# Hidden rows of two blocks of each later expert turned on VectorE instead of TensorE, with the next expert's rows fetched earlier

### Which function is being tuned?

```python
def swiglu(h, w_gate_up, w_down):
    g, u = jnp.split(h @ w_gate_up, 2, axis=-1)
    return (jax.nn.silu(g) * u) @ w_down

def moe_ffn(h, router, w_gate_up, w_down):
    ...
    for e in range(N_EXPERTS):          # 8
        out = out + combine[:, e:e + 1].astype(t.dtype) * swiglu(t, w_gate_up[e], w_down[e])
```

### Which lines change?

In blocks 0 and 5 of experts 1 to 7 VectorE turns `hnE` into `hTE` in on-chip memory, as twelve 32x128 squares in groups of three between the next block's low cuts; TensorE only waits for `hnE`. ScalarE and VectorE split `hTE` one cut later than they split the PSUM copy in the other blocks. The next expert's slots are taken and its rows fetched after block 1 instead of in block 2, `next_dispatch` stands ahead of block 1's product, and the rows are turned four squares a block in blocks 2 to 4 instead of three in blocks 2 to 5.

```diff
--- before.py
+++ after.py
@@ -267,6 +267,7 @@
         hn = carve(NT * FB, NT, FB)
         hT = carve(4096, 2, SEQ)
         silE, hnE = carve(0, EB)[0:CAP], carve(NT * FB, EB)[0:CAP]
+        hTE = carve(4096, 4, CAP)
         hhiE, hloE = (h[:, :, :].rearrange("p a s -> p (a s)").rearrange("p (c s) -> p c s", s=P)[:, :, 0:CAP]
                       for h in (hhi, hlo))
 
@@ -487,6 +488,10 @@
             m = expert_item(i, b, q)
             return m, (E0 + m) % SLOTS, (ECUT + m) % CUTS
 
+        def vector_turns(i, b):
+
+            return b in (0, 5) and not is_first(i)
+
         def k_gain(g, k):
 
             if g == "b" or (g == "head" and k >= avw // P):
@@ -812,10 +817,10 @@
                 act.wait_ge(S(f"slot_full{h}"), upto(i, EXPERT_FILLS, BASE_FILLS[h] + 32 * (m // SLOTS + 1)))
                 nc.scalar.activation(whi[:, j, :], ring[:, h * SLOT:(h + 1) * SLOT], ACT.Copy).then_inc(S("highs"), 1)
 
-            def hidden_high(n):
+            def hidden_high(n, by_vector=False):
 
                 act.wait_ge(S("h_turned"), n)
-                nc.scalar.activation(hhiE, PS[:, 3, 0:4 * CAP].rearrange("p (c s) -> p c s", c=4), ACT.Copy).then_inc(S("h_high"), 1)
+                nc.scalar.activation(hhiE, hTE if by_vector else PS[:, 3, 0:4 * CAP].rearrange("p (c s) -> p c s", c=4), ACT.Copy).then_inc(S("h_high"), 1)
 
             def expert(i, last=False):
                 first = is_first(i)
@@ -825,10 +830,14 @@
                         expert_hi(i, 0, 1)
                     if b > 0 or not first:
                         expert_hi(i, b, 2)
+                    turned = b > 0 and vector_turns(i, b - 1)
+                    if (b > 0 or not first) and not turned:
                         hidden_high(i * NBE + (NB + b))
                     if b == 1 and not first:
                         y_out()
                     expert_hi(i, b, 3)
+                    if turned:
+                        hidden_high(i * NBE + (NB + b), by_vector=True)
                     if b > 0 or not first:
                         expert_hi(i, b, 4)
                         expert_hi(i, b, 5)
@@ -1812,7 +1821,9 @@
                     elif not first:
                         pe.wait_ge(S("h_low"), i * NBE + NB)
                         expert_down(i, 0, NBE - 1)
-                    if b > 0 or not first:
+                    if vector_turns(i, b):
+                        pe.wait_ge(S("h_ready"), i * NBE + (NB + b + 1))
+                    elif b > 0 or not first:
                         turn_expert(i * NBE + (NB + b + 1))
 
             expert(0)
@@ -1918,10 +1929,20 @@
                 v.tensor_tensor(wlo[:, j, :], ring[:, h * SLOT:(h + 1) * SLOT], whi[:, j, :].bitcast(F32),
                                 ALU.subtract).then_inc(S("lows"), 1)
 
-            def hidden_low(n):
+            def turn_hidden(n, squares):
+
+                dve.wait_ge(S("h_ready"), n)
+                for k in squares:
+                    r, q = divmod(k, 4)
+                    done = v.transpose(hTE[32 * q:32 * q + 32, :, 32 * r:32 * r + 32],
+                                       hnE[32 * r:32 * r + 32].rearrange("p (c q f) -> p c q f", c=4, q=4)[:, :, q, :])
+                if k == CAP // 8 - 1:
+                    done.then_inc(S("h_turned"), 1)
+
+            def hidden_low(n, by_vector=False):
 
                 dve.wait_ge(S("h_high"), n)
-                v.tensor_tensor(hloE, PS[:, 3, 0:4 * CAP].rearrange("p (c s) -> p c s", c=4), hhiE.bitcast(F32),
+                v.tensor_tensor(hloE, hTE if by_vector else PS[:, 3, 0:4 * CAP].rearrange("p (c s) -> p c s", c=4), hhiE.bitcast(F32),
                                 ALU.subtract).then_inc(S("h_low"), 1)
 
             def gates():
@@ -2005,32 +2026,48 @@
                         expert_lo(i, 0, 1)
                     if b > 0 or not first:
                         expert_lo(i, b, 2)
+                    turned = b > 0 and vector_turns(i, b - 1)
+                    if turned:
+                        turn_hidden(i * NBE + (NB + b), range(9, 12))
+                    elif b > 0 or not first:
                         hidden_low(i * NBE + (NB + b))
                     expert_lo(i, b, 3)
-                    if b == 2 and not first and not last:
-                        dve.wait_ge(S("fetching"), i)
-                        next_slots(i)
+                    if turned:
+                        hidden_low(i * NBE + (NB + b), by_vector=True)
                     if b > 0 or not first:
                         expert_lo(i, b, 4)
                         expert_lo(i, b, 5)
                     else:
                         expert_lo(i, 1, 0)
+                    if b == 1 and not first and not last:
+                        next_dispatch(i, last)
                     dve.wait_ge(S("silu"), i * NBE + (NB + b + 1))
                     v.tensor_tensor(hnE, PS[0:CAP, expert_bank(i, b) + 1, :], silE, ALU.mult).then_inc(S("h_ready"), 1)
                     if first and b == 2:
                         gates()
-                    if b == (6 if first else 4 if last else 1):
+                    if b == (6 if first else 4 if last else NBE):
                         next_dispatch(i, last)
+                    if b == 1 and not first and not last:
+                        dve.wait_ge(S("h_ready"), i * NBE + (NB + b + 1))
+                        dve.wait_ge(S("fetching"), i)
+                        next_slots(i)
                     if b == 5 and first:
                         next_slots(i)
                     if b < NBE - 1:
+                        turning = vector_turns(i, b)
+                        if turning:
+                            turn_hidden(i * NBE + (NB + b + 1), range(3))
                         if b > 0 or not first:
                             expert_lo(i, b + 1, 0)
+                        if turning:
+                            turn_hidden(i * NBE + (NB + b + 1), range(3, 6))
                         expert_lo(i, b + 1, 1)
-                    if 1 < b < 6 and not first and not last:
+                        if turning:
+                            turn_hidden(i * NBE + (NB + b + 1), range(6, 9))
+                    if 1 < b < 5 and not first and not last:
                         if b == 2:
                             dve.wait_ge(S("rows_in"), i * 16 + 16)
-                        turn_rows(range(CAP // 32 * (b - 2), CAP // 32 * (b - 1)))
+                        turn_rows(range(CAP // 24 * (b - 2), CAP // 24 * (b - 1)))
                 if not last:
                     gathered(i + 1, by_vector=not first)
 
```

### Where does the old version spend its time?

One profiled execution on the slowest core, in us unless ns is written; L12 is line 12 of the kernel. 1 busy time (PEld: TensorE's weight loads), 2 busy tenths in 40 slices (PEclk: granted clock), 3 DMA queues, 4 the chain that ended last, 5 costly groups with the idle time before them and its releaser, 6 DMA issues.

```text
span 1407.0 us, 19827 instructions
## 1 busy us (share of the span) xinstructions
PE 1401.0 (100%) x6685; PEld 1176.6 (84%) x6685; DVE 1227.8 (87%) x1208; ACT 955.6 (68%) x837; POOL 106.4 (8%) x149
## 2 busy tenths in 40 slices
PE   9999999999999999999999999999999999999999
PEld 9998888888988888888888888888888888888887
DVE  7876888778687898899999999999999999999897
ACT  7564444444694777777777777777777777777775
POOL 4111000000023020010010000000001000000000
PEclk9999999999999999999999999999999999999999
DMA  9744655564435899999999999999999999999995
GB/s 327 249 151 155 204 180 191 205 204 135 136 143 192 302 375 387 382 377 393 383 385 387 388 370 386 394 369 374 394 385 377 386 395 366 387 394 371 384 393 208
DMA packets 212110, 441.99 MB, mean 314 GB/s; under 512 B 16112, under 2 KB 56500, under 8 KB 212064
## 3 DMA queue, kind: packets, MB, share of 16 engines
q1 hardware_dynamic: 208640, 431.23, 84.0%
q0 software_dynamic: 3408, 10.16, 2.5%
q10 hardware_dynamic: 16, 0.00, 0.0%
HBM read 435.01 MB, written 6.33 MB: 314 GB/s over the span
## 4 chain that ended last, share of the span: by engine, by line
PE 98%; ACT 1%; DVE 0%; issue 0%; POOL 0%; POOLq 0%
PE PS L1757 21%; PE PS L1758 21%; PE PS L1761 21%; PE PS L1458 5%; PE PS L1459 5%; PE PS L1460 5%; PE PS L1172 3%; PE PS L1220 2%; PE PS L1228 2%; PE PS L1222 2%; PE PS L1271 1%; PE PS L1274 1%; PE PS L1277 1%; PE PS L1746 1%; PE PS L1202 1%; PE PS L1749 1%
## 5 line engine op out<-in xcount | busy, mean ns | idle before, releaser
L1918 DVE TENSOR_TENSOR wlo<-ring,whi 128x2048 fp32r<-128x2048 f32 x334 | 761.2, 2291 | 68.4 <-ACT whi L813 66.2
L813 ACT ACTIVATE whi<-ring 128x2048 fp32r<-128x2048 f32 x334 | 639.8, 1918 | 189.0 <-PE PS L1761 174.2
L1757 PE MATMUL PS<-whi,xhi 128*128 128x512 f32 x864 | 340.8, 394 | 0.0
L1758 PE MATMUL PS<-whi,xlo 128*128 128x512 f32 x864 | 337.0, 390 | 0.0
L1761 PE MATMUL PS<-wlo,xhi 128*128 128x512 f32 x864 | 231.1, 389 | 0.0
L1761 PEld LDWEIGHTS PS<-wlo,xhi 128*128 128x128 f32 x864 | 162.1, 188 | 34.1 <-DVE wlo L1918 0.3
L1758 PEld LDWEIGHTS PS<-whi,xlo 128*128 128x128 f32 x864 | 162.4, 188 | 32.7
L1757 PEld LDWEIGHTS PS<-whi,xhi 128*128 128x128 f32 x864 | 162.3, 188 | 32.3
L1757 PE MATMUL PS<-whi,hhi 128*128 128x512 f32 x440 | 171.4, 389 | 0.0
L1758 PE MATMUL PS<-whi,hlo 128*128 128x512 f32 x440 | 171.2, 389 | 0.0
L1761 PE MATMUL PS<-wlo,hhi 128*128 128x512 f32 x440 | 117.8, 390 | 0.0
(11 more groups left out here) (402 smaller groups left out, 1604.9 us busy)
## 6 DMA issues: line engine op xcount, KB each, us to landing
ring<-in_moe_w_gate_up SPq DMA_DIRECT2D x448, 512.0 KB, 6.9
ring<-in_moe_w_down SPq DMA_DIRECT2D x224, 512.0 KB, 7.5
ring<-in_dense_w_gate_up SPq DMA_DIRECT2D x56, 512.0 KB, 4.5
ring<-in_dense_w_down SPq DMA_DIRECT2D x28, 512.0 KB, 4.3
ring<-in_a_w_in SPq DMA_DIRECT2D x12, 768.0 KB, 8.6
ring<-in_mem_w_kv SPq DMA_DIRECT2D x4, 1024.0 KB, 8.7
ring<-in_a_w_out SPq DMA_DIRECT2D x4, 1024.0 KB, 5.0
ring<-in_b_w_out SPq DMA_DIRECT2D x4, 1024.0 KB, 6.3
```

What stands on the lines that cost most here:

```text
L813: nc.scalar.activation(whi[:, j, :], ring[:, h * SLOT:(h + 1) * SLOT], ACT.Copy).then_inc(S("highs"), 1)
L1757: mm(out_, lhsT=xh, rhs=whi[:, j, c0:c0 + HD], start=begin, stop=False)
L1758: mm(out_, lhsT=xl, rhs=whi[:, j, c0:c0 + HD], start=False, stop=False)
L1918: v.tensor_tensor(wlo[:, j, :], ring[:, h * SLOT:(h + 1) * SLOT], whi[:, j, :].bitcast(F32), ALU.subtract).then_inc(S("lows"), 1)
```

### What were the times without the change?

| | |
|---|---|
| time, median of 3 runs | 1408.87 us (1408.41 to 1408.89) |
| the profiled execution: time, span | 1408.95 us, 1407.0 us |
| busy over the span: TensorE, its weight loads | 1401.0 us (100%), 1176.6 us (84%) |
| busy over the span: VectorE, ScalarE, GpSimd | 1227.8 us (87%), 955.6 us (68%), 106.4 us (8%) |
| read from HBM | 435.01 MB, 314 GB/s over the span |
| from 907 to 1024 us (one expert, 117 us): VectorE, ScalarE busy; DMA | 109.17 us, 88.13 us; 381 GB/s |

### Did it help?

The edit hardly moved the run time (+0.34%).

The changed kernel takes 1413.47 us (median of 6 runs, 1413.36 to 1413.86) against 1408.74 us for the kernel before on the same chip (6 runs): ratio 1.0034, 95% interval 1.0024 to 1.0044, slower by 4.7 us. The profiled execution's span grew from 1407.0 to 1411.9 us.

The account below looks back on a forecast made before the run. The prediction took TensorE to bound the expert stage: 1408.9 us - 5.6 for saved turns + 6.6 for waits at six experts' starts = 1409.9 us. It predicted 1409.5 us, 8 times in 10 between 1404.3 and 1412.8.

Parts of the forecast that it names:

- turning one block's hidden rows there costs 0.40 us: Expert stage, TensorE: a block's turn takes 0.33 us, about 0.40 with slower first matmuls; 14 turns removed save 5.6 us.
- The squares cost VectorE 3.8 us a block: From the sixth block to the next expert: 3.8 us of squares against 2.2 us of room, a lag of 1.6 us.
- That lag makes TensorE wait 1.1 us: At the start of six experts TensorE waits 1.6 + 0.4 - 0.9 = 1.1 us for low rows, 6.6 us in all.
- Within the blocks the cuts have more room, and the lag just fits: Within the experts' blocks, VectorE's low cuts were claimed to stay in time despite the squares; no size given.
- The forecast's own 1.6 + 0.4 us: At the next expert's start: VectorE's lag of 1.6 us plus TensorE being 0.40 us earlier.
- The earlier fetch and the larger lumps of rows cost no bounding engine anything: Expert stage: the earlier fetch of rows was said to take work from no bounding engine; no time added.
- The forecast's way to a slower kernel: Fourth low cut behind turned blocks late by some 0.3 us 13 times, giving 1413.8 us; slower by over 0.2%: chance 0.24.

### Why was the prediction wrong?

The change made the kernel slower by 4.7 us (1408.74 to 1413.47 us), where 1409.5 us and no clear difference were forecast. The main cause is VectorE's lack of time: the twelve squares of a block take it 3.8 us, and behind them its low cuts (the low parts of the weights) come too late for TensorE. With eleven of the twelve squares left out, and all else as in the change, the kernel took 1402.99 us.

The forecast, step by step:

- TensorE bounds the experts, and turning one block's hidden rows there costs 0.40 us, 5.6 us for 14 blocks. Right: with the squares left out an expert took 116.24 us instead of 117.04, 0.40 us a block.
- The squares cost VectorE 3.8 us a block and put it 1.6 us behind at the next expert's start. Right: that expert's first low cut ended 22.32 us after the sixth block's product began, against 20.74 before.
- That lag makes TensorE wait 1.1 us at the start of six experts, 6.6 us. The mechanism was right, the size a little high: the wait cost 0.82 us, 4.9 in all, because TensorE had itself been held up by 0.25 us in the block before. (The forecast read the end of that low cut before the change 0.06 us too early: it took a third of three overlapping cuts, 2.23 us, where one lasts 2.29. That is too little to matter.) With VectorE turning only block 0 this wait vanished; with only block 5 it stayed, and the kernel took 1414.84 us.
- "Within the blocks the cuts have more room, and the lag just fits" is the step that failed. It put no number on that room. Before the change the fourth low cut behind the sixth block was ready 1.99 us before TensorE loaded it. The change made it 1.82 us later and TensorE, without its turn, 0.41 us earlier: 2.23 us, 0.24 too many. Behind the first block there had been 2.45 us, and the cut missed there too. The forecast's own 1.6 + 0.4 us would have left nothing to spare. TensorE waited at this cut behind every turned block, which cost 0.25 us 14 times, 3.5 us in all. A part of the 1.82 us isn't the squares' own time: a low cut with squares behind it takes 2.33 us to the next start, where two low cuts in a row take 2.21, and the product loses as much. There are four such places up to that cut where there was one, some 0.35 us more. By this working the cut would have been just in time without that loss; no run tries it by itself.
- The end of the last expert was left out of the sum. Its last turn, which TensorE still makes, stands between the two halves of the down product and waited for the late product: 1.7 us. With only the block before it turned by TensorE again, the kernel took 1411.95 us.
- The earlier fetch and the larger lumps of rows cost no bounding engine anything. Right as far as measured: alone they gave 1408.85 us, ratio 1.0001.

In sum -5.6 + 3.5 + 4.9 + 1.7 = +4.5 us, where the forecast had -5.6 + 6.6 = +1.0. The forecast's way to a slower kernel did name the wait at the fourth cut, and its 1413.8 us are close to the measured time, but in part by luck: its wait at the experts' start was 1.7 us too large in all, and that stood in for the 1.7 us at the end of the last expert that it lacked.

With the next expert's first low weights made before the low part of its tokens, the wait at the experts' start was no longer seen, but the kernel still took 1410.85 us: about half of what that wait had cost came back as waits behind the next turned block. So this order alone doesn't cure the lag: with VectorE busy for 115 of 117 us, it wasn't worked off before the next turned block.

The Trainium skill (VectorE: DVE Perf Modes, "The three transpose paths" and "Rules for kernel authors") says that VectorE turns 32x32 blocks only, and advises TensorE for a full turn where PSUM will do as its target. The trace agrees: twelve VectorE instructions of 302 ns stood in for four TensorE transposes that took 0.40 us of TensorE's time.

### What carries over to other kernels?

Work that moves from a bounding engine to one that is 93% busy (109 of 117 us) has to fit each deadline of that engine, not its idle time in sum: write down, for every product that the bounding engine takes from it in the stretch, when it is ready and when it is needed, from the timeline. A lag also doesn't end where the block ends; follow it until the receiving engine waits for something again, and look at the stretch that is written apart (first or last pass), where deadlines may stand earlier.

### What did the runs show of the hardware?

- On VectorE a tensor operation can start before the end of the low cut (128x2048, 2.29 us) ahead of it: two low cuts in a row take 4.49 us, so 2.20 from start to start. In the turned blocks a 32x128 square behind a low cut starts only after its end: 1026.85 to 1029.18 is 2.33 us. It isn't so for every square. In the trace before the change, the first of the next expert's row squares starts before the low cut ahead of it ends, at 978.74 where that ends at 978.82:

```profile
974.21 4.61 DVE L1918 TENSOR_TENSOR wlo<-ring,whi 128x2048 fp32r<-128x2048 f32 x2 [0.32 <-ACT whi L813]
978.74 1.32 DVE L1982 STREAM_TRANSPOSE xT<-xn 32x256 f32<-32x256 f32 x3
```

  It is so in each of the six experts that turn rows, before and after the change, and only for this square, which reads and writes partitions 0 to 31, where a low cut's operands begin too; all other squares behind a low cut read or write others, and start 0.03 us after its end. That the partitions decide it is not tried here.
- A wait of TensorE costs less than it shows: after the 0.34 us wait four weight loads took 0.81 us to the next one's start (1039.03 to 1039.84) instead of 0.90, and of 1.01 us waited at an expert's start 0.82 were left in its period.
